# First transfers, key projections of two heads and the sums of squares reordered at the start of a decoder block

## The diff under test

The first two weight tiles hold feature tiles 0 to 3 and 4 to 7 of both heads 0 and 1, where they held one head each. Step K2(k) multiplies token tile k by both heads; K2(0) to K2(5) and K(0,3) stand ahead of qr, and K(1,3) stands ahead of stats. The first transfers are one block of both heads' keys (128 KB) and a third of token tile 0, then what is left of both; vecs comes through ScalarE's queue; the second weight tile comes behind token tile 2. The own tokens and the constants come ahead of qr(4)'s weights. VectorE adds the squares of tiles 3 to 7 in steps qr(0) to qr(4), puts the gain on the own tokens ahead of token tile 7, and ScalarE squares tiles 6 and 7 in K(0,3) and qr(0).

```diff
-    plan = [("K", h, q) for q in range(4) for h in range(2)][:-1]
-    plan += [("qr", k) for k in range(KT)] + [("stats",), ("K", 1, 3)]
+    plan = [("K2", k) for k in range(KT - 2)] + [("K", 0, 3)]
+    plan += [("qr", k) for k in range(KT)] + [("K", 1, 3), ("stats",)]
...
-FIRST_TRANSFER_NS, TOKENS_NS = -8700, {("K", 0): 1, ("K", 1): 9}
+FIRST_TRANSFER_NS, TOKENS_NS = -6900, {("K", 0): 3, ("K", 1): 6, ("qr", 3): 1}
...
+ADD_AT = {k: ("qr", n) for k, n in zip(range(3, KT), (0, 1, 2, 3, 4))}
...
-    scalar, vector = Queue(scalar_work, SCALAR_FIRST, 12500), Queue(vector_work, VECTOR_FIRST, 22000)
+    scalar, vector = Queue(scalar_work, SCALAR_FIRST, 15500), Queue(vector_work, VECTOR_FIRST, 17000)
...
-            sp.dma_start(vecs[:, :], t["vecs"]).then_inc(S["const_in"], 16)
-            load(next(tiles))
-            for k in range(KT):
+            tile = next(tiles)
+            sp.dma_start(w_raw[tile][:, 0:2 * P], t["w"][0, :, 0:2 * P]).then_inc(S["ka_in"], 16)
+            sp.dma_start(xt_raw[:, 0, 0:PART], t["xt"][0, :, 0:PART]).then_inc(S["xt_part_in"], 16)
+            sp.dma_start(xt_raw[:, 0, PART:LQ], t["xt"][0, :, PART:LQ]).then_inc(S["xt_in0"], 16)
+            sp.dma_start(w_raw[tile][:, 2 * P:D], t["w"][0, :, 2 * P:D]).then_inc(raw_in[sem_of[tile]], 16)
+            for k in range(1, KT):
                 sp.dma_start(xt_raw[:, k, :], t["xt"][k]).then_inc(S[f"xt_in{k}"], 16)
-                if k == 0:
+                if k == 2:
                     load(next(tiles))
             sp.dma_start(xo_raw[:, :, :], t["xo"]).then_inc(S["xo_in"], 16)
-            sp.dma_start(xq[:, :], t["x_own"]).then_inc(S["xq_in"], 16)
-            for dst, src in ((ident[:, :], t["ident"]), (lamv[:, :, :], t["lamv"])):
-                sp.dma_start(dst, src).then_inc(S["const_in"], 16)
             for tile in tiles:
+                if tile == ("qr", 4):
+                    sp.dma_start(xq[:, :], t["x_own"]).then_inc(S["xq_in"], 16)
+                    for dst, src in ((ident[:, :], t["ident"]), (lamv[:, :, :], t["lamv"])):
+                        sp.dma_start(dst, src).then_inc(S["const_in"], 16)
...
+            def both_keys(k):
+
+                if k == 0:
+                    pe.wait_ge(S["ka_lo"], 1)
+                    w_h, w_l = w_hi["K", 0], w_lo["K", 0]
+                else:
+                    w_h, w_l = weights(("K", k // 4))
+                for n in range(3):
+                    pe.wait_ge(S["xt_lo"], k + 2 if k or n else 1)
+                    part = slice(n * PART, (n + 1) * PART)
+                    for h in range(2):
+                        block = 2 * (k % 4) + h
+                        cols = slice(block * P, (block + 1) * P)
+                        mm = passes(psum[:, KEY_BANKS[h][n], 0:PART], w_h[:, cols], w_l[:, cols],
+                                    xt_hi[k][:, part], xt_lo[k][:, part], k == 0, False)
...
+            nc.scalar.dma_start(vecs[:, :], t["vecs"]).then_inc(S["vecs_in"], 16)
...
+                if step in (("K", 0, 3), ("qr", 0)):
+                    square_xt(KT - 1 if step[0] == "qr" else KT - 2)
...
+            for k in range(1, KT):
+                if k == KT - 1:
+                    dve.wait_ge(S["xo_in"], 16)
+                    nc.vector.tensor_tensor(xo_gain[:, :, :], xo_raw[:, :, :],
+                                            g_mix.unsqueeze(2).broadcast_to([P, KT, P]), ALU.mult)\
+                        .then_inc(S["xo_gain"], 1)
                 split_xt(k)
-                if k == 0:
+                if k == 2:
                     low_part(dve, nc.vector, waiting.pop(0)).then_inc(S["w_lo"], 1)
-                if k >= 3:
+                if k in (3, 4):
                     add_squares(k - 2)
...
             for i, step in enumerate(PLAN):
                 rests_until(2 * i)
+                for k, at in ADD_AT.items():
+                    if at == step:
+                        add_squares(k)
```

More of the change, by code:

```diff
@@ L145, in make_stream @@
         if s[0] == "K":
-            tiles = [s[:2]]
+            tiles = [s[:2] if s[1] >= 2 else ("K", 1)]
+        elif s[0] == "K2":
+            tiles = [("K", s[1] // 4)]
         elif " " in s[0]:
@@ L175, in step_ns @@
         return (9800, 4900, 4200, 3500, 2850, 2850, 2850, 2850, 5500)[s[1]]
-    return {"K": 2860, "stats": 2400, "bcast": 1400, "S": 2000, "T": 1000, "retU": 3800, "daU": 7000,
+    return {"K": 2860, "K2": 2860, "stats": 2400, "bcast": 1400, "S": 2000, "T": 1000, "retU": 3800, "daU": 7000,
             "daV": 1780, "qrT": 900, "qaT": 900, "tT": 900, "yrT": 600, "ydT": 600,
@@ L230 @@
 A_SPLIT_AT = {("retU", d + 1): js for d, js in enumerate(((0,), (1,), (2,), (3,), (4, 5), (6,), (8,)))}
-SCALAR_FIRST = {**dict.fromkeys(P_SPLIT_AT, 900), ("K", 5, 1): 1400, **dict.fromkeys(A_SPLIT_AT, 800),
+SCALAR_FIRST = {("K", 0, 3): 1060, ("qr", 0): 1060, **dict.fromkeys(P_SPLIT_AT, 900), ("K", 5, 1): 1400, **dict.fromkeys(A_SPLIT_AT, 800),
                 ("T", DA_HEADS - 1): 1050, ("retU", 3): 3200, ("daU", 3): 5000, ("qr", 4): 1250, ("score", 2): 2150, ("score", 4): 2150,
                 ("score", 6): 200}
-VECTOR_FIRST = {**dict.fromkeys(P_SPLIT_AT, 1100), ("K", 5, 1): 1700, **dict.fromkeys(A_SPLIT_AT, 900),
+VECTOR_FIRST = {**dict.fromkeys(ADD_AT.values(), 1240), **dict.fromkeys(P_SPLIT_AT, 1100), ("K", 5, 1): 1700, **dict.fromkeys(A_SPLIT_AT, 900),
                 ("T", DA_HEADS - 1): 1200, ("wr", 9): 5200, ("score", 3): 2400, ("score", 5): 2400, ("score", 6): 1400}
@@ L308, in place_tiles @@
         wish = max(landed, use - early_ns(tile))
-        if tile in TOKENS_NS:
+        if tile in (("K", 0), ("K", 1)):
             n = min(fits, key=lambda n: (free[n], n))
@@ L331 @@
     "pe_step": "TensorE ended a step of PLAN",
-    "const_in": "ident, vecs or lamv is in", "xo_in": "the core's own transposed tokens are in",
+    "vecs_in": "vecs is in", "const_in": "ident or lamv is in",
+    "ka_in": "the first block of both heads' key weights is in", "ka_hi": "ScalarE rounded it",
+    "ka_lo": "VectorE worked out its rest", "xt_part_in": "the first third of the first transposed tokens is in", "xo_in": "the core's own transposed tokens are in",
     **{f"xt_in{k}": "a tile of all transposed tokens is in" for k in range(KT)},
@@ L453, in build @@
         cells += [(w_at + 8 * PITCH + D * n, ("score", BLOCKS), after("retU", d)) for n, d in enumerate((3, 4, 6))]
-        cells += [(min(xt_raw_at + LQ * k + LQ * k % 8, w_at + 14600 - D), ("K", k > 2 and k < 6, 1 + (k > 4) + (k > 5)), ("tT", 0), "sq_sum", k)
+        added = [("K2", 2), ("K2", 3)] + [ADD_AT[k] for k in range(3, KT)]
+        cells += [(min(xt_raw_at + LQ * k + LQ * k % 8, w_at + 14600 - D), added[k - 1], ("tT", 0), "sq_sum", k)
                   for k in range(1, KT)]
         cells += [(xt_raw_at, ("stats",), ("tT", 0))]
-        cells += [(w_at + 14624, ("K", 0, 3), ("bcast",), "sq_sum", KT - 1), (w_at + 15648, None, ("gate", 3, KT - 1)),
+        cells += [(w_at + 14624, ("qr", 4), ("bcast",), "sq_sum", KT - 1), (w_at + 15648, None, ("gate", 3, KT - 1)),
                   (gate_a_at, ("score", BLOCKS), ("gate", 2, KT - 1))]
@@ L734, in keys @@
                     pe.wait_ge(S["p_out"], 9)
-                w_h, w_l = weights(("K", h))
+                w_h, w_l = weights(("K", max(h, 1)))
                 for k in (2 * q, 2 * q + 1):
-                    pe.wait_ge(S["xt_lo"], k + 1)
-                    cols = slice(k * P, (k + 1) * P)
+                    pe.wait_ge(S["xt_lo"], k + 2)
+                    block = k if h >= 2 else 2 * (k % 4) + h
+                    cols = slice(block * P, (block + 1) * P)
                     for n in range(3):
@@ L742, in keys @@
                                     xt_hi[k][:, part], xt_lo[k][:, part], k == 0, k == KT - 1)
+                return mm
+            def both_keys(k):
[9 more added lines that the diff above has]
+                        block = 2 * (k % 4) + h
+                        cols = slice(block * P, (block + 1) * P)
+                        mm = passes(psum[:, KEY_BANKS[h][n], 0:PART], w_h[:, cols], w_l[:, cols],
+                                    xt_hi[k][:, part], xt_lo[k][:, part], k == 0, False)
                 return mm
@@ L924, in run @@
                     return keys(*n)
+                if kind == "K2":
+                    return both_keys(*n)
                 if kind == "stats":
@@ L932, in run @@
                 if kind == "qrT":
-                    pe.wait_ge(S["const_in"], 16 * 3)
+                    pe.wait_ge(S["const_in"], 16 * 2)
                     pe.wait_ge(S["qr_out"], 2)
@@ L1075, in turned, with split_xt @@
                     copy(dst[:, 4 * m:4 * m + 4, :], four(b), scale).then_inc(S[ready], 1)
-            def split_xt(k):
-                act.wait_ge(S[f"xt_in{k}"], 16)
-                if k == 0:
-                    act.wait_ge(S["const_in"], 16)
-                copy(xt_hi[k][:, :], xt_raw[:, k, :], g_mix[:, k:k + 1]).then_inc(S["xt_hi"], 1)
```

(54 more changed lines are left out.)

## The computation

```python
u = rmsnorm(h, norm_mix_g)                    # h: 16 meta tokens and 1024 tokens, 1024 features
proj = u @ w_in
qa, ka, va, qr, kr, vr, gr_out, g_a, g_r = jnp.split(proj, SPLIT_POINTS, axis=-1)
y_da = diff_attention(qa, ka, va, lam, lam_init, head_g)     # 8 heads, two maps of 64 dimensions each
y_ret = head_rms(retention(qr, kr, vr)) * silu(gr_out)       # 4 heads
h = h + (sigmoid(g_a) * (y_da @ w_proj_da) + sigmoid(g_r) * (y_ret @ w_proj_ret)) @ w_out
h = h + square(relu(rmsnorm(h, norm_mlp_g) @ w_up)) @ w_down
out = rmsnorm(h, final_norm_g)[:, 16:]
```

## Baseline

| | |
|---|---|
| time, median of 3 runs | 569.66 us (567.24 to 570.38) |
| profiled execution, its own time | 569.48 us |
| its span on the slowest core (2) | 567.6 us |
| granted TensorE clock on that core | 0.980 |
| TensorE busy | 536.6 us (95%) |
| VectorE busy | 382.6 us (67%) |
| ScalarE busy | 319.5 us (56%) |
| HBM over the span | 109.71 MB read, 194 GB/s |

### Its profile

One profiled execution on the slowest core, in us unless ns is written; L12 is line 12 of the kernel. 1 busy time (PEld: TensorE's weight loads), 2 busy tenths in 40 slices (PEclk: granted clock), 3 DMA queues, 4 the chain that ended last, 5 costly groups with the idle time before them and its releaser, 6 DMA issues.

```text
span 567.6 us, 7096 instructions; the slowest of 8 cores (556.1 to 567.6 us)
## 1 busy us (share of the span) xinstructions
PE 536.6 (95%) x2716; PEld 448.6 (79%) x2716; DVE 382.6 (67%) x508; ACT 319.5 (56%) x416; POOL 0.2 (0%) x4
## 2 busy tenths in 40 slices
PE   2999899999999999999899999999999899999995
PEld 1978576997897798777588888888888677888884
DVE  3897572283576777668767966524426779998985
ACT  4876363443336454555778655354326667867772
POOL 0000000000000000000000000000000000000000
PEclk9999899999999999996999999999999989999999
DMA  8999829014102312369646465474329999999981
GB/s 235 330 337 333 268 61 299 10 39 148 37 1 76 111 30 83 111 180 321 195 130 241 148 191 207 159 237 171 113 75 278 327 329 335 324 342 335 323 296 38
DMA packets 30530, 110.71 MB, mean 195 GB/s; under 512 B 3520, under 2 KB 3904, under 8 KB 30368
## 3 DMA queue, kind: packets, MB, share of 16 engines
q1 hardware_dynamic: 30352, 110.05, 59.9%
q10 hardware_dynamic: 144, 0.20, 0.1%
HBM read 109.71 MB, written 0.52 MB: 194 GB/s over the span
## 4 chain that ended last, share of the span: by engine, by line
PE 81%; DMA 6%; DVE 6%; ACT 4%; issue 2%; SPq 0%; DVEq 0%; ACTq 0%
PE psum L682 22%; PE psum L683 22%; PE psum L684 21%; DMA w_raw<-in_w 4%; PE psum L814 3%; PE psum L813 3%; PE psum L916 3%; PE psum L722 2%; DMA xt_raw<-in_xt 2%; PE psum L706 2%; PE psum L820 1%; DVE w_lo L670 1%; DVE xt_raw L1345 1%; PE psum L838 1%; ACT xt_hi L1053 1%
## 5 line engine op out<-in xcount | busy, mean ns | idle before, releaser
L670 DVE TENSOR_TENSOR w_lo<-w_raw,w_hi 128x1024 fp32r<-128x1024 f32 x170 | 199.2, 1219 | 46.3 <-ACT w_hi L1053 45.8
L1053 ACT ACTIVATE w_hi<-w_raw 128x1024 fp32r<-128x1024 f32 x170 | 174.6, 1057 | 78.5 <-DMA w_raw<-in_w 49.4
L682 PE MATMUL psum<-xt_hi,w_hi 128*128 128x348 f32 x192 | 63.4, 330 | 11.4 <-DVE xt_lo L1334 11.4
L683 PE MATMUL psum<-xt_lo,w_hi 128*128 128x348 f32 x192 | 62.5, 326 | 0.0
L684 PE MATMUL psum<-xt_hi,w_lo 128*128 128x348 f32 x192 | 62.4, 325 | 0.0
L682 PEld LDWEIGHTS psum<-xt_hi,w_hi 128*128 128x128 f32 x192 | 36.8, 192 | 12.8 <-issue 12.1
L682 PE MATMUL psum<-w_hi,xo_hi 128*128 128x512 f32 x84 | 36.8, 438 | 4.5 <-DVE w_lo L670 4.5
L1118 ACT ACTIVATE z<-z,few 128x1044 f32<-128x1044 f32 x16 | 18.7, 1167 | 35.2 <-DVE few L1413 31.6
L683 PEld LDWEIGHTS psum<-xt_lo,w_hi 128*128 128x128 f32 x192 | 36.7, 191 | 0.0
L684 PEld LDWEIGHTS psum<-xt_hi,w_lo 128*128 128x128 f32 x192 | 36.7, 191 | 0.0
L1408 DVE CUSTOM_DVE_ANT_0 z<-psum,bias 128x1044 f32<-128x1044 f32 x16 | 19.9, 1246 | 24.2 <-PE psum L814 24.1
(11 more groups left out here) (214 smaller groups left out, 1090.7 us busy)
## 6 DMA issues: line engine op xcount, KB each, us to landing
w_raw<-in_w SPq DMA_DIRECT2D x184, 512.0 KB, 13.9
xt_raw<-in_xt SPq DMA_DIRECT2D x8, 522.0 KB, 11.5
x_raw<-in_w SPq DMA_DIRECT2D x8, 512.0 KB, 6.3
decay<-in_decay SPq DMA_DIRECT2D x1, 1504.0 KB, 11.2
bias<-in_dist SPq DMA_DIRECT2D x1, 522.0 KB, 4.0
xo_raw<-in_xo SPq DMA_DIRECT2D x1, 512.0 KB, 16.7
xq<-in_x_own SPq DMA_DIRECT2D x1, 512.0 KB, 17.4
x_res<-in_x_own SPq DMA_DIRECT2D x1, 512.0 KB, 19.1
```

Source lines behind the costliest of these rows:

```text
L670: return engine.tensor_tensor(lo[:, :], raw[:, 0:lo.shape[-1]], hi[:, :].bitcast(F32), ALU.subtract)
L682: nc.tensor.matmul(out, st_hi, mv_hi, start=first, stop=False)
L683: nc.tensor.matmul(out, st_hi, mv_lo, start=False, stop=False)
L1053: return nc.scalar.activation(dst, src, func, scale=scale)
```

## Forecast, written ahead of the run

The prediction took VectorE to limit the stretch up to qr's rests and the chain of the norms to set the later order. The chain's 3 us shift lasts to the end: 569.66 - 3 = 566.6 us, range 563.8 to 570.0.

## Timing with the edit

New time over old: 1.0052, so slower.

| | before | changed |
|---|---|---|
| time, median of 17 runs each, same chip | 569.73 us | 571.82 us |
| profiled execution: span of the slowest core | 567.6 us (core 2) | 569.2 us (core 3) |
| granted TensorE clock on that core | 0.980 | 0.982 |
| transfers into SBUF and out, whole span | 110.71 MB | 110.71 MB |

The ratio is 1.0052, 95% interval 1.0038 to 1.0065: the change costs 0.5%, 2 us by the medians and 3 us by the ratio, where I had forecast a gain of 3 us.

A forecast was written before the change was run, and what follows sets the result against it.

The forecast's parts named there:

- first matmul near 7 us, 4 us earlier: At the kernel's start, smaller first transfers and roundings let TensorE's first matmul come near 7 us instead of 11.08 us.
- VectorE should reach qr 7 only 1 to 2 us earlier: In qr's rests, VectorE's work stays the same and token tiles land by transfers alone, so the gain is 1 to 2 us.
- the chain of the norms starts about 3 us sooner: Behind qr, the chain that started at 50.62 us comes about 3 us sooner, and the shift lasts to the end.
- the way to the other side: In qr, additions make TensorE wait, its clock falls, chain up to 2.5 us later: about 572 us; chance of slower 0.06.

## Afterwards

### Why the prediction was wrong

**What was measured.** I forecast 566.6 us, 3 us faster. The kernel took 571.82 us against 569.73, 0.5% slower, outside the range of 563.8 to 570.0.

**The main cause.** At full clock TensorE was not what held the stretch after the first keys; VectorE was, with the transfers behind it. The change starts TensorE 3.5 us earlier (mean of 8 cores, 11.28 to 7.75 us), but VectorE begins the rest of token tile 3 at 17.3 us in both kernels, has work without a gap from there to the first rest of qr (but for 0.8 us on one core), and has the same work to do up to qr's last rest. Among the rests of qr it is idle for 1.9 us more than before, so that it starts the last of them 2.3 us later. Inside the eight steps of qr, the own tokens' retention queries, TensorE then waits 4.2 us in the mean, where it did not wait at all before. The steps take 16.5 us instead of 11.3 (the waits, 0.4 us of a lower clock, and some 0.2 us more at each stop), and qr ends 0.9 us later than before. From there another 1.1 us is lost up to the gates (below), which makes 2.0 us: the start of the transposes of t, the product that follows the first gates, goes from 80.85 to 82.87 us. The program behind that gives little of it back (481.0 us in the mean against 481.7 us). On the slowest core's whole time it is 2 to 3 us.

**The step "first matmul near 7 us, 4 us earlier" held in the mean and not on every core.** It came at 5.8 to 9.9 us. The first 128 KB were rounded at 3.2 to 3.4 us on four cores and at 6.0 to 7.6 us on the other four. The Trainium skill, "DMA: Bandwidth & Descriptors", section "Anatomy of one DMA — SWDGE (gpsimd) path", puts a transfer issued through GpSimd at about 2.0 us plus its bytes at 436 GB/s, which by that page would be an estimate of 2.3 us for 128 KB; the transfers here are issued by SyncE. The four quick cores come near it (2.6 us from issue at 0.74 us to rounding at 3.34 us), the others took more than twice that. The prediction also let each rounding take a third of its time; the quarter of the key tile took 0.42 us of 1.06, and the third of the token tile 0.58 us of 1.16.

**The step "VectorE should reach qr 7 only 1 to 2 us earlier" is the one that failed.** It starts that rest, the last of the eight, 2.3 us later in the mean (44.46 against 42.20 us), and 3.9 us later on the slowest cores (45.76 against 41.85 us). Between the first and the last of these rests it is now idle for 2.1 us, where it was for 0.2 us. I had seen that a rest and an addition together take 2.4 us against TensorE's 1.4 us a step, and then summed VectorE's work as if it would run without gaps. The three waits of TensorE on core 0 of the changed kernel show what happened. This is its timeline, one row for each wait:

```profile
36.29 0.47 PE L692 MATMUL psum<-w_hi,xo_hi 128*128 128x512 f32 x1 [0.76 <-DVE w_lo L680]
...
39.93 0.47 PE L692 MATMUL psum<-w_hi,xo_hi 128*128 128x512 f32 x1 [2.02 <-DVE w_lo L680]
...
44.63 0.47 PE L692 MATMUL psum<-w_hi,xo_hi 128*128 128x512 f32 x1 [1.71 <-DVE w_lo L680]
```

and the rows of VectorE and ScalarE that end them:

```profile
34.92 1.23 DVE L680 TENSOR_TENSOR w_lo<-w_raw,w_hi 128x1024 fp32r<-128x1024 f32 x1 [0.89 <-ACT w_hi L1085]
36.06 2.59 DVE L1385 TENSOR_TENSOR xt_raw<-xt_raw 128x1044 f32<-128x1044 f32 x2
38.57 2.35 DVE L680 TENSOR_TENSOR w_lo<-w_raw,w_hi 128x1024 fp32r<-128x1024 f32 x2
40.84 1.24 DVE L1385 TENSOR_TENSOR xt_raw<-xt_raw 128x1044 f32<-128x1044 f32 x1
43.25 2.36 DVE L680 TENSOR_TENSOR w_lo<-w_raw,w_hi 128x1024 fp32r<-128x1024 f32 x2 [1.18 <-ACT w_hi L1085]
```

```profile
33.82 1.06 ACT L1085 ACTIVATE w_hi<-w_raw 128x1024 fp32r<-128x1024 f32 x1 [2.21 <-DMA w_raw<-in_w]
35.29 1.06 ACT L1085 ACTIVATE w_hi<-w_raw 128x1024 fp32r<-128x1024 f32 x1 [0.41 <-DMA w_raw<-in_w]
...
42.16 2.01 ACT L1085 ACTIVATE w_hi<-w_raw 128x1024 fp32r<-128x1024 f32 x2 [3.13 <-PE psum L694]
```

The first wait (0.76 us) is the transfer of qr 4: ScalarE sat idle for 2.21 us until it was in. TensorE had caught up with the transfers. The second (2.02 us) is two additions, 36.06 to 38.65 us, in front of the rest of qr 5, whose rounding had been done by 36.35 us. The third (1.71 us) is hidden one step back. The planner put the rounded part of qr 7 where token tile 7's squares lay, so ScalarE had to wait for the last addition, which ends at 42.08 us; it starts at 42.16 us, and on every one of the eight cores it starts within 0.1 us of that addition's end. The profile names TensorE as releaser of that row, but TensorE's step that it names had ended by 37.92 us. So 3.7 of the 4.5 us on this core stand behind additions. The second wait stands on seven cores, the third on six. I had counted neither the pair of additions in front of one rest nor the place that the last one frees. The Trainium skill, "VectorE: DVE Perf Modes", section "The TRN2 errata — SBUF-src ops pay a fixed extra latency per instruction", gives (N + 151) / 0.96 ns for such an fp32 addition, 1.245 us for 1044 columns; the trace agrees with 1.24 us.

**The step "the chain of the norms starts about 3 us sooner" failed with it.** It starts 3.2 us later in the mean (54.13 against 50.96 us). 0.9 us of that is qr's later end. The other 2.3 us come because the program now ends K(1,3), the last step of the keys (2.9 us), first and places five rests of attention's queries (qa) instead of four ahead of the chain. With only the sums put back ahead of K(1,3), the chain started 2.2 us sooner (at a clock of 0.94). Of the 2.3 us about 1.1 reach the gates, since one step of qa more is done by then: 0.8 us as a longer wait for the rest behind the chain (1.99 against 1.15 us), and 0.2 us as a lower clock on one core more.

**What I named as the way to the other side is what came.** I gave 572 us to a path on which additions among the rests make TensorE wait in each step of qr, the granted clock falls and the chain starts up to 2.5 us later, and a chance of 0.06 to a slower kernel. TensorE waited ahead of up to three of the eight steps, and the chain started 3.2 us later. The clock's part is small and on some cores only: on cores 3 and 4 the granted clock was 0.83 from 40 to 50 us after the first two of those waits, and 1.00 on the other six. It cost those two cores 1.7 us each, and they had no third wait. From 28 us to the transposes of t the lower clock cost 1.1 us in the mean of the changed kernel and 0.4 us before (an estimate: the time, times the share that was not granted).

**The size and the sign went with TensorE's clock.** On a chip that granted 0.81 in this stretch (0.94 over the span) the very same kernel was faster than the kernel before, 0.9963 (0.9941 to 0.9985). The first matmul still comes at 7.95 us, but slower matmuls meet VectorE's rests later and wait 1.37 us instead of 4.17 us, and 0.24 us instead of 1.99 us at the chain. Chip and clock changed together, and no trace of the kernel before was taken there, so that the clock turns the sign is argued from these waits. The nearest to it is the kernel before with only K(1,3) moved ahead of the sums, 0.9996 (0.9966 to 1.0025) of its time at the same clock on another chip: it starts the transposes of t at 88.27 us, and the changed kernel at 86.24 us. With the five additions cut to 8 columns, at that clock, the waits fell to 0.25 us and qr ended 1.4 us sooner. That shows that the additions' time on VectorE is what TensorE waits for there; the whole time did not fall with it (582.07 against 581.73 us). With the additions put back ahead of all rests, the kernel took 583.6 us against 581.7: their place among the rests is the better of the two, in part because the one long wait ahead of qr brought the granted clock down. That the additions are also what costs the time at full clock rests on the trace of the first comparison; no experiment ran at that clock. The transfers are the rival left open: from 40 to 50 us they moved 342 GB/s with the DMA engines at a share of 1.00, which makes 1.5 us for a weight tile of 512 KB (an estimate), against TensorE's 1.4 us a step at full clock. How much TensorE would wait for them alone, without the additions, was not tested. The share of the order of K(1,3) and the sums at full clock, 1.1 us, is worked out from stage ends and was not tested there. At 0.94 that order made no difference (0.9963 against 0.9962).

**What the new start lacks.** Only the keys per block and the small transfers, with both other parts undone, took 1.0006 (0.9978 to 1.0034) of the time before, at the clock of 0.94. The second weight tile's rest moved from a gap of VectorE (11.61 us before) to 16.98 us, between token tiles 2 and 3, so that VectorE begins token tile 3's rest at 18.33 us where it was 17.01 (slowest cores; in the mean of the 8 cores 17.30 against 17.33 us). The 2 us by which VectorE's first rest came sooner in the mean were used up there.

### What to carry to other kernels

An earlier start of the engine that waits is worth what the engine that feeds it can follow. Before counting such a gain, write down the feeding engine's list of work up to the last thing the stage needs; if that list is as long as before, the gain becomes waits. Work moved "behind" something else on the same engine has still to be placed in a gap: look for what waits for it, also through the memory that it frees, and not only for who reads its result. And where two engines are nearly level, compare at the clock at which the kernel will run: the same change gave +0.5% on a chip that granted 1.00 in this stretch, and -0.4% on one that granted 0.81.

### What the runs showed of the hardware

The granted clock of 0.81 is neither of TensorE's two levels (1.2 and 2.4 GHz, 0.5 and 1.00 of full). These are windows of the changed kernel at the lower clock, slowest core; TensorE was busy without a break throughout:

```profile
150.00:170.00 20.00, 20.00 (x100) 17.66 (x100) 9.83 (x17) 8.91 (x16) 0.00 (x0) 0.81 0.22 82
170.00:190.00 20.00, 20.00 (x103) 17.26 (x101) 12.56 (x21) 8.34 (x14) 0.00 (x0) 0.89 0.10 27
190.00:210.00 20.00, 20.00 (x107) 16.87 (x106) 14.99 (x23) 10.46 (x17) 0.00 (x0) 1.00 0.18 60
```

The Trainium skill, "TensorE: Matmul & The Clock Gate", Part 1 (The HAM clock gate), tells of a peak-current limiter that takes a whole die to 13/16 of the clock (0.81) when three of its cores run dense matmuls, and holds it while the load lasts. The level agrees. The duration does not: it was lifted near 180 us with TensorE as busy as ahead of it. In the first comparison the same kernels ran the same stretch at 1.00, with all eight cores at work.

The landing of a first transfer of 128 KB differed between cores of one chip in one execution: its reader started 3.2 to 7.6 us after the program's first instruction, although each core issued it at 0.74 us. Why four cores had it so much sooner than the other four, the traces don't show.

At a granted clock of 0.81 a single wait of TensorE could bring it lower for the work behind it: after one wait of 1.7 to 3.4 us ahead of qr the clock was 0.60 to 0.68 from 35 to 40 us on 13 of 16 cores, and 0.81 on the other three (the kernels with the additions ahead of all rests, with and without the sums moved back).
